# Prompt attention: output sums of the first six units in three PSUM banks instead of one

## What was changed

The output sums and the turned-back results of units 0 to 5 go round banks 6, 1 and 3; from unit 6 on they use bank 6 alone, as before. Tiles 0 to 3 have at most 512 keys, so that their logits fill only banks 0 and 2. The first product of a unit now waits for the last unit that used the same bank, and the first logits of tile 4, which fill banks 1 and 3 again, wait until six units are normalised.

```diff
+        def sum_bank(n):
+
+            return (6, 1, 3)[n % 3] if n < KVG * 3 else 6
+
+        def sum_free(n):
+
+            return max((i + 1 for i in range(n) if sum_bank(i) == sum_bank(n)), default=0)
...
                     wait(pe, lg_used, k - 1)
+                    if t == 4 and hc % AH == 0 and i == 0:
+                        pe.wait_ge(normed, KVG * 3)
...
                     if kb == 0:
-                        wait(pe, normed, n)
+                        wait(pe, normed, sum_free(n))
...
-                        last = mm(PS[:, 6, :], vp[a][:, kb, g * HD:(g + 1) * HD],
+                        last = mm(PS[:, sum_bank(n), :], vp[a][:, kb, g * HD:(g + 1) * HD],
...
-                        last = nc.tensor.transpose(PS[:, 6, j * P:(j + 1) * P], oT[:, j * P:(j + 1) * P],
+                        last = nc.tensor.transpose(PS[:, sum_bank(n), j * P:(j + 1) * P], oT[:, j * P:(j + 1) * P],
...
-                cp(oT[:, :], PS[:, 6, :]).then_inc(o_out, 1)
+                cp(oT[:, :], PS[:, sum_bank(n), :]).then_inc(o_out, 1)
...
-                        last = v.tensor_scalar(att[:, s, j * HD:(j + 1) * HD], PS[:, 6, j * P:(j + 1) * P],
+                        last = v.tensor_scalar(att[:, s, j * HD:(j + 1) * HD], PS[:, sum_bank(n), j * P:(j + 1) * P],
```

## What the kernel has to compute

```python
logits = jnp.einsum('bqgrd,bqkgd->bqgrk', q, k_g) * ATT_HEAD_DIM ** -0.5
logits = logits - slopes[None, None, :, :, None] * dist[:, :, None, None, :]
logits = jnp.where(valid[:, :, None, None, :], logits, -jnp.inf)
p = jax.nn.softmax(logits, axis=-1)
out = jnp.einsum('bqgrk,bqkgd->bqgrd', p, v_g)
```

## The kernel as it stood

| | before |
|---|---|
| time, median of 3 (lowest to highest) | 2698.95 us (2697.03 to 2699.86) |
| span of the profiled execution | 2695.0 us |
| TensorE busy in the span | 2509.9 us, 93% |
| VectorE busy | 1911.0 us, 71% |
| ScalarE busy | 1411.0 us, 52% |
| TensorE busy, 1615 to 1665 us (units 1 to 6) | 7.37, 6.78, 7.04, 6.98 and 7.47 us in stretches of 10 us |
| granted clock there, 1 is full speed | 0.89, 0.83, 0.66, 1.00 and 0.83 |
| TensorE busy, 1700 to 1800 us | 93.52 us of 100, granted clock 1.00 |

### Its profile

The page is one execution under the profiler, slowest core; times in us unless marked ns, Lnnn a source line. Parts: engine busy times, 40 slices in busy tenths (PEclk is TensorE's granted clock), DMA queues, the critical chain, the costliest instruction groups (busy, mean ns, idle before and its releaser), DMA issues. The chain is left out here.

```text
span 2695.0 us, 39672 instructions
## 1 busy us (share of the span) xinstructions
PE 2509.9 (93%) x14787; PEld 2181.6 (81%) x14787; DVE 1911.0 (71%) x3236; ACT 1411.0 (52%) x2559; POOL 770.5 (29%) x779
## 2 busy tenths in 40 slices
PE   7999979999999999998989967999999988899997
PEld 5887779999999888998966745777787777788886
DVE  3799878988998899538668856777776666444443
ACT  3678657677777662223456645655555555322221
POOL 0011324334343343435446753322121131000000
PEclk8999989999999999999999978999999999999999
DMA  7330063232234433367545442221110056322210
GB/s 245 116 99 4 1 211 98 93 92 86 89 93 152 142 98 99 98 205 229 175 139 175 166 155 86 78 59 49 43 44 24 28 176 240 122 90 94 94 63 24
DMA packets 187481, 294.71 MB, mean 109 GB/s; under 512 B 29451, under 2 KB 131734, under 8 KB 185751
## 3 DMA queue, kind: packets, MB, share of 16 engines
q1 hardware_dynamic: 164489, 220.30, 26.1%
q0 software_dynamic: 22800, 71.88, 7.5%
HBM read 181.92 MB, written 110.20 MB: 108 GB/s over the span
## 5 line engine op out<-in xcount | busy, mean ns | idle before, releaser
L797 PE MATMUL PS<-project_wh,project_xh 128*128 128x256 f32 x1224 | 347.4, 284 | 0.0
L797 PE MATMUL PS<-project_wl,project_xh 128*128 128x256 f32 x1224 | 346.6, 283 | 0.0
L797 PE MATMUL PS<-project_wh,project_xl 128*128 128x256 f32 x1224 | 346.6, 283 | 0.0
L797 PE MATMUL PS<-project_xh,project_wh 128*128 128x384 f32 (+1 forms) x880 | 314.5, 357 | 20.6 <-DMA project_xl<-x_parts 20.6
L797 PE MATMUL PS<-project_xh,project_wl 128*128 128x384 f32 (+1 forms) x880 | 314.2, 357 | 0.0
L797 PE MATMUL PS<-project_xl,project_wh 128*128 128x384 f32 (+1 forms) x880 | 314.1, 357 | 0.0
L2318 DVE TENSOR_TENSOR attend_ptl<-PS,attend_pth 128x512 fp32r<-128x512 f32 x272 | 185.2, 688 | 170.2 <-ACT attend_pth L2176 169.6
L909 DVE TENSOR_SCALAR_CACHE_REDUCE spare_spare<-all_S,project_cand 128x768 bf16<-128x768 f32 (+8 forms) x288 | 291.5, 1036 | 0.0
L797 PEld LDWEIGHTS PS<-project_wh,project_xh 128*128 128x128 f32 x1224 | 235.0, 192 | 0.0
L797 PEld LDWEIGHTS PS<-project_wl,project_xh 128*128 128x128 f32 x1224 | 234.9, 192 | 0.0
L797 PEld LDWEIGHTS PS<-project_wh,project_xl 128*128 128x128 f32 x1224 | 234.9, 192 | 0.0
(11 more groups left out here) (337 smaller groups left out, 6084.5 us busy)
## 6 DMA issues: line engine op xcount, KB each, us to landing
project_raw<-in_w_in SPq DMA_DIRECT2D x80, 512.0 KB, 4.0
featT<-project_st POOLq DMA_DIRECT2D x66, 192.0 KB, 2.4
all_S<-featT SPq DMA_DIRECT2D x12, 1024.0 KB, 6.0
featT<-project_st POOLq DMA_DIRECT2D x44, 256.0 KB, 2.3
x_parts<-index_s_x POOLq DMA_DIRECT2D x10, 1024.0 KB, 7.2
gate_s<-project_st POOLq DMA_DIRECT2D x68, 128.0 KB, 2.2
gate_a<-project_st POOLq DMA_DIRECT2D x68, 128.0 KB, 2.6
ssd_x<-x_tok SPq DMA_DIRECT2D x17, 512.0 KB, 5.0
```

What stands on the lines that cost most here:

```text
L797: last = nc.tensor.matmul(PS[:, r % 8, 0:w], lhsT, rhs, start=(k == 0 and j == 0), stop=(k == KT - 1 and j == 2))
```

## Measured

The edit hardly moved the run time (+0.21%).

The changed kernel takes 2704.48 us (median of 10, 2697.52 to 2709.41), the kernel before 2697.41 us beside it (median of 10, 2693.56 to 2699.99): a ratio of 1.0021, 95% interval 1.0013 to 1.003. It is slower, by about 0.2%. The profiled execution has a span of 2701.5 us.

The account below looks back on a forecast made before the run. It took TensorE's waits for bank 6 in the first six units of prompt attention as the limit, with ScalarE's casts next. 2.65 + 3.05 + 0.2 + 0.4 = 6.3 us saved gave 2692.7 us, range 2689.5 to 2697.0.

Parts of the forecast that it names:

- the waits of 2.38, 2.96 and 1.39 us: TensorE's waits for bank 6 ahead of the first products of units 2, 3 and 6; only these go away.
- The first term: Behind unit 2's products, ScalarE casts unit 3's first block at about 1628.5 instead of 1631.17: 2.65 us sooner.
- The second term: Unit 3's exponentials end at 1638.60, so the next cast begins at about 1639.2 instead of 1642.25: another 3.05 us.
- units 4 and 5 give 0.2 us and unit 6 0.4: Late low part leaves hardly 0.1 us in unit 4, the same for unit 5; unit 6 gives 0.4 of 1.39.
- The way to the other side: Longer TensorE standstill in units 4 and 5, half clock, some 10 us of slower matmuls: 2703 us; chance of slower 0.03.
- the lead would be kept to the end: After the first six units TensorE is nearly full and later loads wait on the same progress, keeping the 6.3 us.

Follow-up runs that it names:

- both pairs of traces: Changed kernel and kernel before, traced first and then again unedited; again: 2702.82 us, ratio 1.0015, copy 0 to copy 8 86.30 against 83.32 us.

## Review

### Why the prediction was wrong

I forecast 2692.7 us, 6.3 us faster; measured was 2704.48, 7 us slower. Units are timed here from one copy of the output sums on ScalarE to the next; from unit 0's copy to unit 8's the kernel before took 83.07 us and the changed one 86.22. The main cause of what was measured: three banks remove TensorE's wait for the output sums, but the first logits of the following units then wait for queries that GpSimd splits only behind its multiplication of an earlier unit's result, which takes the whole lead back; and the idle time that TensorE now has ahead of the last products of units 4 and 5 is followed by half clock, by which units 5 to 7 took 3.25 us longer.

- That the waits of 2.38, 2.96 and 1.39 us ahead of the first products would vanish: right. The trace after shows none of them.
- The first term, 2.65 us from unit 2, where the next cast can follow ScalarE's copy: right. Unit 2 fell from 10.04 to 7.30 us, by 2.74.
- The second term, 3.05 us from unit 3, was the step that failed. It took ScalarE's exponentials as the only thing that stands behind the products. For both terms to add up, the exponentials of unit 4 had to end 2.65 us sooner as well; they ended 24.50 us behind unit 0's copy, before the change 24.38. For the logits of unit 4 now waited 2.14 us and those of unit 5 2.30 us for the low part of their queries. Unit 3 gave 0.03 us, and unit 4 grew from 10.52 to 13.19 us, so that units 2 to 4 together gave 0.10 us. It was to be seen in the trace before: GpSimd ended the low parts for units 4 and 5 at 1630.75 and 1641.57 us, and the logits followed at 1630.89 and 1641.86. Two chains ended nearly together, and only the one that ended last showed as a wait; the logits of unit 6 even waited 0.40 us for their queries. With the queries split one unit earlier unit 3 took 8.18 us, 2.64 less than before the change, and the whole stretch from unit 0's copy to unit 8's 80.32 us against 86.22; the same edit without the three banks left the time where it was (ratio 1.0004).
- That units 4 and 5 give 0.2 us and unit 6 0.4: wrong in sign. The reading was right that the last product waits for a low part made late. But with the other products done ahead, TensorE stands still for 2.43 and 2.85 us in front of that one product, and the granted clock behind is half (0.50 and 0.51, with 128x512 matmuls of 0.63 us instead of 0.39). The same 39, 46 and 58 matmuls of units 5 to 7 kept TensorE busy for 31.27 us instead of 27.81 (9.67 + 11.07 + 10.53 against 8.78 + 9.19 + 9.84), and the units took 37.26 us instead of 34.01. With eight throwaway matmuls in each of the two idle stretches they took 34.07, and the kernel 2698.96 us (ratio to before 1.0003, 0.9995 to 1.0012). The price of 3.25 us is a rough one: three traces of kernels with one bank gave 34.01, 32.86 and 35.55 us for these units.
- The way to the other side was named: TensorE stands still for longer in one piece in units 4 and 5, half clock follows, 2703 us. Half clock did follow, but hardly longer pieces: before the change TensorE stood still for 2.52 us ahead of the first product of each of these units, now for 2.43 and 2.85 us ahead of the last one. Why the clock falls behind these and less behind those stays open. The price was too high (10 us against 3.25) and the gain that it was to eat wasn't there, so that 2703 came near the measured time by luck. Its chance of 0.03 was too small.
- That the lead would be kept to the end: there was no lead left to keep, but what holds from unit 8 on is the difference as it stands. From there to the end of prompt attention's unit 30 both kernels take the same (479.99 us after, 480.11 before).

The stage explains 3.0 to 3.2 us of the loss in both pairs of traces. The two timings give 7.1 and 4.1 us; with the second this agrees within the interval, and by the first, whose interval begins at 1.0013 or 3.5 us, 0.3 us at least are left over. Where they fall stays open. Unit 31 took 21.14 to 21.22 us in four traces and 22.73 to 22.76 in four others, the changed kernel's both among the long ones, but one of the two of the kernel before as well.

The Trainium skill, "Perfetto Trace Analysis", section "Optimizing Tensor Performance", says that independent groups of matmuls should go round different PSUM banks, so that one is emptied while the next is computed. The traces agree as to the wait (unit 2 became 2.74 us shorter) and show that here the rule alone doesn't make the kernel faster: the next wait must be moved too.

### What to carry to other kernels

Before a wait is taken away, look for what else the waiting work needs, and when that arrived: an input that came 0.1 to 0.3 us ahead of its use shows no wait, and yet it is the next limit. In a stretch where TensorE has gaps, work that is done earlier can just move the gaps, and what follows them can run at half clock. So move the second chain in the same edit (here the order of GpSimd's work), and check the granted clock of the units behind, not only the wait that was removed.

### What the runs showed of the hardware

Throwaway matmuls can pay for themselves: sixteen of them, put into two waits of TensorE where they took 2.00 and 1.97 us, made the stretch from unit 0's copy to unit 8's 2.41 us shorter; the granted clock was 1.00 in unit 5, where it was 0.77 without them. An idle stretch's length alone doesn't tell whether the clock falls: in the kernel before, TensorE stood still for 2.52 us ahead of unit 4's products and for 2.52 us ahead of unit 5's. Behind the first the granted clock was 1.00 (1649 to 1656 us), behind the second it was 0.50 from 1661.6 to 1664.6 us:

```profile
1649.52 0.47 PE L2003 MATMUL PS<-attend_pth,attend_vh 128*128 128x512 f32 x1 [2.52 <-DVE attend_att L2331]
1649.83 0.39 PE L2003 MATMUL PS<-attend_pth,attend_vl 128*128 128x512 f32 x1
...
1660.21 0.47 PE L2003 MATMUL PS<-attend_pth,attend_vh 128*128 128x512 f32 x1 [2.52 <-DVE attend_att L2331]
...
1662.62 0.63 PE L2003 MATMUL PS<-attend_pth,attend_vl 128*128 128x512 f32 x1
```

Nor does it fall in the same place each time: in two traces of the same kernel before, unit 4 took 10.52 and 12.06 us, at a clock of 0.86 and 0.79.

The Trainium skill, "TensorE: Matmul & The Clock Gate", section "A second HAM failure mode: psum-queue depth-cycling", tells of a kernel whose short idle times between groups of matmuls, as it goes round PSUM banks, make the clock go to and fro between its two levels. The traces here agree: TensorE is idle up to 3 us at a time, and the same 128x512 matmul takes 0.39 or 0.63 us. Both are found in the kernel with one bank too, so that going round the banks isn't needed for it here.
